# Splitting operands by a rounding copy and one subtraction instead of a mask, with one sum for two norms and an earlier product tile

**Profiler page.** One profiled execution on the slowest core, in us unless ns is written; L12 is line 12 of the kernel. 1 busy time (PEld: TensorE's weight loads), 2 busy tenths in 40 slices (PEclk: granted clock), 3 DMA queues, 4 the chain that ended last, 5 costly groups with the idle time before them and its releaser, 6 DMA issues.

```text
span 2082.7 us, 26295 instructions
## 1 busy us (share of the span) xinstructions
PE 1944.5 (93%) x9054; PEld 1352.6 (65%) x9055; DVE 1277.9 (61%) x2070; ACT 748.7 (36%) x1273; POOL 770.5 (37%) x1231
## 2 busy tenths in 40 slices
PE   7998999999999998998999999999999889898785
PEld 5873467888887785456888888667766567433232
DVE  7566567668843637667667864699974785411113
ACT  4256734334422336663434442321224442111000
POOL 0425766666500103676675630055632020111110
PEclk9999999999999999999999999999999999999898
DMA  4210122322233321112233323333322153599985
GB/s 164 91 64 21 62 91 101 110 95 108 96 103 109 120 87 49 41 61 100 95 109 121 105 94 98 109 112 120 113 81 82 41 213 155 214 368 425 419 366 227
DMA packets 42555, 278.13 MB, mean 134 GB/s; under 512 B 7186, under 2 KB 7570, under 8 KB 20560
## 3 DMA queue, kind: packets, MB, share of 16 engines
q1 hardware_dynamic: 31248, 237.66, 30.9%
q0 software_dynamic: 10192, 27.50, 3.6%
q10 hardware_dynamic: 1008, 11.53, 1.4%
HBM read 262.29 MB, written 23.69 MB: 137 GB/s over the span
## 4 chain that ended last, share of the span: by engine, by line
PE 74%; DVE 12%; DMA 6%; ACT 4%; issue 2%; POOL 1%; SPq 0%; ACTq 0%; POOLq 0%; DVEq 0%
PE bank L942 11%; PE bank L944 11%; PE bank L943 11%; DMA all_slots<-in_experts 4%; PE bank L1157 3%; PE bank L1159 3%; PE bank L1158 3%; PE bank L1438 3%; PE bank L1077 2%; PE bank L1091 2%; PE bank L1189 1%; PE bank L1441 1%; PE bank L1191 1%; PE bank L1190 1%; PE bank L1052 1%
## 5 line engine op out<-in xcount | busy, mean ns | idle before, releaser
L942 PE MATMUL bank<-h_high,w_high 128*128 128x512 f32 x1040 | 407.8, 392 | 10.5 <-ACT h_high L1848 6.4
L944 PE MATMUL bank<-h_high,w_low 128*128 128x512 f32 x1040 | 404.8, 389 | 0.0
L943 PE MATMUL bank<-h_low,w_high 128*128 128x512 f32 x1040 | 404.8, 389 | 0.0
L1703 ACT ACTIVATE w_high<-extra 128x2048 fp32r<-128x2048 f32 (+2 forms) x97 | 169.7, 1749 | 283.0 <-DVE w_low L2210 283.0
L2207 DVE TENSOR_SCALAR extra<-ring 128x2048 int32<-128x2048 int32 (+2 forms) x97 | 110.8, 1143 | 210.3 <-PE bank L944 114.3
L942 PEld LDWEIGHTS bank<-h_high,w_high 128*128 128x128 f32 x1040 | 195.1, 188 | 65.2 <-ACT h_high L1848 8.0
L944 PEld LDWEIGHTS bank<-h_high,w_low 128*128 128x128 f32 x1040 | 195.2, 188 | 40.6
L943 PEld LDWEIGHTS bank<-h_low,w_high 128*128 128x128 f32 x1040 | 195.2, 188 | 39.7
L2210 DVE TENSOR_TENSOR w_low<-ring,extra 128x2048 fp32r<-128x2048 f32 (+2 forms) x97 | 203.9, 2102 | 3.3
L1158 PE MATMUL bank<-act_low,w_high 128*128 128x512 f32 x264 | 102.9, 390 | 0.0
L1832 ACT ACTIVATE work<-bank,par 128x512 f32<-128x512 f32 x88 | 66.1, 772 | 77.3 <-PE bank L944 77.3
(11 more groups left out here) (586 smaller groups left out, 4148.1 us busy)
## 6 DMA issues: line engine op xcount, KB each, us to landing
all_slots<-in_experts SPq DMA_DIRECT2D x29, 2048.0 KB, 18.1
ring<-in_w_ffn_in SPq DMA_DIRECT2D x44, 1024.0 KB, 4.8
all_slots<-in_experts SPq DMA_DIRECT2D x30, 1024.0 KB, 24.0
ring<-in_w_ffn_out SPq DMA_DIRECT2D x32, 704.0 KB, 4.1
ring<-in_w_feature SPq DMA_DIRECT2D x14, 1024.0 KB, 4.8
ring<-in_w_rest SPq DMA_DIRECT2D x9, 1024.0 KB, 4.8
ring<-in_w_out SPq DMA_DIRECT2D x8, 1024.0 KB, 4.9
powers_d<-work POOLq DMA_DIRECT2D x16, 512.0 KB, 3.3
```

The lines of the kernel that those rows point to most:

```text
L942: pe.matmul(dst, high[:, at], h_high[:, k, :], start=p == 0, stop=False)
L943: pe.matmul(dst, high[:, at], h_low[:, k, :], start=False, stop=False)
L944: return pe.matmul(dst, low[:, at], h_high[:, k, :], start=False, stop=p == KD - 1)
L1703: act.activation(w_high[par_][:, lo:words], w_part[par_][:, lo:words], ACT.Copy).then_inc(w_split, 1)
```

**Starting point.**

| what | value |
|---|---|
| time, median of 3 (lowest to highest) | 2083.32 us (2080.16 to 2084.77) |
| profiled execution, and its span | 2084.41 us, 2082.7 us |
| granted TensorE clock, mean | 0.986 |
| TensorE busy | 1944.5 us (93%) |
| VectorE busy | 1277.9 us (61%) |
| ScalarE busy | 748.7 us (36%) |
| GpSimd busy | 770.5 us (37%) |
| masks of weight blocks, VectorE, 97 | 110.8 us, 1143 ns each |
| subtractions of weight blocks, VectorE, 97 | 203.9 us, 2102 ns each |
| copies of weight blocks, ScalarE, 97 | 169.7 us, 1749 ns each |

**Computes.**

```python
for l in range(2):                                   # first block
    proj = rms_norm(x, attn_norm[l]) @ w_in[l]
    ...                                              # three kinds of attention, a norm of each output
    x = x + concat([o_mla, o_diff, o_ch]) @ w_out[l]
    x = x + conv_ffn(rms_norm(x, ffn_norm[l]), ...)  # in-product, width-3 convolution, silu(g) * u, out-product
x = rms_norm(x, final_norm)
h = rms_norm(x, norm_mix_g)                          # second block begins: two norms in a row
q, k, v, f, u_ssm, g_attn, g_ssm = split(h @ w_in)
y_attn = forgetting_attention(q, k, v, f)
y_ssm = s5(u_ssm, ...)                               # state-space scan: B u, recurrence, C state, GELU, GLU
x = x + (sigmoid(g_attn) * (y_attn @ w_proj_attn) + sigmoid(g_ssm) * (y_ssm @ w_proj_ssm)) @ w_out
x = x + hier_moe(rms_norm(x, norm_ffn_g), ...)       # 32 experts, two for each token
```

**Modification.** The mask is gone everywhere: ScalarE first copies the operand itself into the fp32r high part, and VectorE then subtracts that high part from the operand. ScalarE now waits for the arrival of the weights and for the buffer to come free. In a norm's splitting VectorE runs two tiles ahead of the subtraction instead of one. For the two norms in a row one joint sum of squares, scaled by the square root of (final gain squared + eps) and with eps squared added to its mean, gives the factor of the second norm directly; the first norm's own factor is used only later. Of the fill products seven behind these sums become one, and the four behind the first pair of states go. Behind the first pair stand three product tiles instead of two, behind the last one instead of two. ScalarE's loop over the feed-forward tiles is written out. Further edits renumber semaphores and shift where splits stand.

```diff
-MID_OF_PAIR = [range(0, 2)] + [range(3 * p - 1, min(3 * p + 2, FIRST_QK)) for p in range(1, ST // 2)]
+MID_OF_PAIR = [range(3 * p, min(3 * p + 3, FIRST_QK)) for p in range(ST // 2)]
+SPLIT_MID_AT = (1, 2, 3, 4, 6, 7, 8, 10, 11, 12, 14)
...
-            norm_sum(FINAL, bank[7], "norm2", 0, idle=bank[2])
-            norm_sum(FINAL, bank[6], "norm2", 1, part=1)
-            keep_busy(bank[2], 7)
+            norm_sum(FINAL, bank[6], "norm2", 0, part=1, idle=bank[2])
+            norm_sum(FINAL, bank[7], "norm2", 1)
+            keep_busy(bank[2], 1)
...
             for pair in range(0, ST, 2):
-                if pair == 2:
-                    keep_busy(bank[3], 4)
...
-                def split_high(n, par_, words=SLOT, lo=0):
-
-                    act.wait_ge(w_lowered, n + (l * SPLITS + 1))
-                    act.activation(w_high[par_][:, lo:words], w_part[par_][:, lo:words], ACT.Copy).then_inc(w_split, 1)
-
+                def round_weights(n, par_, words=SLOT, lo=0, at=l):
+
+                    act.wait_ge(arrived[n % RING], at * (LAYER_BLOCKS // RING * 16) + 16 * (n // RING + 1))
+                    act.activation(w_high[par_][:, lo:words], ring[n % RING][:, lo:words], ACT.Copy).then_inc(w_rounded, 1)
+
+                if l == 0:
+                    round_weights(0, 0, lo=PLAIN * 2 * P)
+                round_weights(1, 1)
                 act.wait_ge(pe_done, done(l, "norm", 0))
                 root(l * 2)
...
             act.wait_ge(pe_done, done2("norm2", 0))
-            act.activation(sum_tiles[0], bank[7][:], ACT.Ln, scale=1.0 / D, bias=c("eps")).then_inc(final_log, 1)
+            act.activation(sum_tiles[3], bank[6][:], ACT.Ln, scale=1.0 / D, bias=eps_squared).then_inc(final_log, 1)
             act.wait_ge(final_log, 1)
-            act.activation(sum_tiles[1], sum_tiles[0], ACT.Exp, scale=-1.0).then_inc(final_act, 1)
-            act.activation(rstd[:, 1, :], sum_tiles[0], ACT.Exp, scale=-0.5).then_inc(final_act, 1)
-            act.wait_ge(final_step, 1)
-            act.activation(sum_tiles[1], sum_tiles[2], ACT.Ln, scale=1.0 / D, bias=c("eps")).then_inc(final_log, 1)
+            act.activation(rstd[:, 0, :], sum_tiles[3], ACT.Exp, scale=-0.5).then_inc(final_act, 1)
...
-                def mask_and_lower(slot, par_, words, count, lo=0):
-
-                    dve.tensor_scalar(w_part[par_][:, lo:words].bitcast(I32), ring[slot][:, lo:words].bitcast(I32), HIGH_BITS,
-                                      None, ALU.bitwise_and).then_inc(w_masked, 1)
-                    dve.wait_ge(w_masked, count)
-                    dve.tensor_tensor(w_low[slot][:, lo:words], ring[slot][:, lo:words], w_part[par_][:, lo:words],
-                                      ALU.subtract).then_inc(w_lowered, 1)
...
+                def lower(slot, par_, words, count, lo=0):
+
+                    dve.wait_ge(w_rounded, count)
+                    dve.tensor_tensor(w_low[slot][:, lo:words], ring[slot][:, lo:words], w_high[par_][:, lo:words],
+                                      ALU.subtract).then_inc(w_split, 1)
...
-            mix_c()
-            dve.wait_ge(final_act, 2)
-            dve.wait_ge(pe_done, done2("norm2", 1))
-            dve.tensor_tensor(sum_tiles[2], bank[6][:], sum_tiles[1], ALU.mult).then_inc(final_step, 1)
-            dve.wait_ge(final_act, 3)
-            dve.tensor_tensor(rstd[:, 0, :], rstd[:, 1, :], sum_tiles[3], ALU.mult).then_inc(final_step, 1)
-            dve.wait_ge(final_step, 2)
-            for k in range(KD + 1):
+            mix_c_first()
+            dve.wait_ge(final_act, 1)
+            for k in range(KD + 2):
```

More of the change, by code:

```diff
@@ L189, in squares_at @@
 def squares_at(i, k, part=0):
-    return SQUARES_AT[i] + ((2 * k + part) if i == FINAL else k) + 1
+    return SQUARES_AT[i] + ((2 * k + 1 - part) if i == FINAL else k) + 1
 def sums_at(i, k, part=0):
-    return SUMS_AT[i] + ((2 * (k - 1) + part) if i == FINAL else k - 1) + 1
+    return SUMS_AT[i] + ((2 * (k - 1) + 1 - part) if i == FINAL else k - 1) + 1
 def done(l, *name):
@@ L531, in build @@
         y5 = [rstd[:, 0, :], rt_tiles[1]]
-        h2_part = work[:, 0:KD * T].rearrange("p (k t) -> p k t", k=KD)
-        mid_part = [work[:, KD * T + n * SLOT:KD * T + (n + 1) * SLOT] for n in range(2)]
         qk_place = extra[:, 0:8 * T].rearrange("p (c t) -> p c t", c=8)
@@ L1230, in state_outputs @@
                 a_ = pair // 4
+                if pair == 0:
+                    pe.wait_ge(cmixed, 1)
                 pe.wait_ge(rotated, pair + 2)
@@ L1689, in square @@
                     act.wait_ge(summed, sums_at(i, k - 2, part))
-                act.activation(pair[k % 2] if k else acc, x[:, k, :], ACT.Square, scale=c("final_norm", k) if part else 1.0)\
+                act.activation(pair[k % 2] if k else acc, x[:, k, :], ACT.Square, scale=joint_gains[:, k:k + 1] if part else 1.0)\
                    .then_inc(squares, 1)
@@ L1785, in _ @@
                         continue
-                    if t == 1:
-                        split_high(FEATURE_BLOCKS + 1, (FEATURE_BLOCKS + 1) % 2)
+                    if t == 0:
+                        round_weights(FEATURE_BLOCKS + 1, (FEATURE_BLOCKS + 1) % 2)
                     elif t == 2:
                         mla_roots()
-                    elif t == 5:
-                        split_high(BLOCKS_PROJ - 1, (BLOCKS_PROJ - 1) % 2, block_words(BLOCKS_PROJ - 1))
+                    elif t == 4:
+                        act.wait_ge(pe_done, done(l, *last_use(FEATURE_BLOCKS)))
+                        round_weights(BLOCKS_PROJ - 1, (BLOCKS_PROJ - 1) % 2, block_words(BLOCKS_PROJ - 1))
                     if kind == "diff" and t % 2 == 0:
@@ L1811, in _ @@
                     act.activation(orst[n][:], orst[n][:], ACT.Exp, scale=-0.5).then_inc(out_rstd, 1)
-                split_high(BLOCKS_PROJ + 1, 1)
                 for p, k in enumerate(TILE_ORDER[1]):
-                    act.wait_ge(h_lowered, l * (3 * KD) + (KD + p + 1))
-                    act.activation(h_high[:, k, :], h_part[:, k, :], ACT.Copy).then_inc(h_split, 1)
+                    act.wait_ge(out_normed, l * KD + (p + 1))
+                    act.activation(h_high[:, k, :], h[:, k, :], ACT.Copy).then_inc(h_rounded, 1)
+                    if p == 1:
+                        round_weights(BLOCK_OUT + 1, 1)
                 for m in range(KD):
-                    if m % 2 and m // 2 + 2 < BLOCKS_OUT:
-                        split_high(BLOCKS_PROJ + m // 2 + 2, m // 2 % 2)
+                    if m in (1, 3, 5):
+                        act.wait_ge(pe_done, done(l, "w_out", m))
+                        round_weights(BLOCK_OUT + m // 2 + 2, m // 2 % 2, lo=PLAIN * 2 * P if m == 5 else 0)
                     act.wait_ge(x_added, l * (2 * KD) + (m + 1))
                     square(l * 2 + 1, m)
-                    if m == 5:
-                        split_high(SPLIT_FFN, 0, lo=PLAIN * 2 * P)
+                round_weights(BLOCK_FFN_IN + 1, 1)
                 act.wait_ge(pe_done, done(l, "norm", 1))
@@ L1843, in conv_g @@
                     return par[:, bass.ds(j + lo, 1)]
-                split_high(SPLIT_FFN + 1, 1)
                 for p, k in enumerate(TILE_ORDER[2]):
[L1847 to L1858, removed]
+                    act.wait_ge(normed, l * (2 * KD) + (KD + k + 1))
+                    act.activation(h_high[:, k, :], h[:, k, :], ACT.Copy).then_inc(h_rounded, 1)
@@ L1859, in _, with round_acts @@
                 words = block_words(BLOCK_FFN_OUT)
-                def act_high_parts(lo, hi):
+                def round_acts(lo, hi):
                     for n in range(lo, hi):
[L1863 to L1868, removed]
+                        act.wait_ge(ffn_act, l * JF + (n + 1))
+                        act.activation(act_high[n], act_ff[:, n, :], ACT.Copy).then_inc(act_rounded, 1)
@@ L1869, in _ @@
+                for j in range(JF - 2):
+                    conv_tap(j, j % 2, done(l, "ffn_in", j, 0), l * JF + (j - 1) if j >= 2 else None)
+                    round_weights(BLOCK_FFN_IN + j + 2, j % 2)
                     silu(j % 2, l * (2 * JF) + 2 * (j + 1))
-                    act_high_parts(2 * (j - LOOPED), 2 * (j - LOOPED) + 2)
+                    if j >= LOOPED:
+                        round_acts(2 * (j - LOOPED), 2 * (j - LOOPED) + 2)
                 conv_tap(JF - 2, 0, done(l, "ffn_in", JF - 2, 0), l * JF + (JF - 3))
-                split_high(SPLIT_OUT, 0, words)
+                round_weights(BLOCK_FFN_OUT, 0, words)
@@ L1883, in _ @@
+                round_out(1)
+                round_acts(EARLY, ACTS_FIRST)
+                round_out(2)
+                round_acts(ACTS_FIRST, JF - 1)
                 silu(1, l * (2 * JF) + 2 * JF)
-                act_high_parts(JF - 1, JF)
-                out_high(3)
+                round_acts(JF - 1, JF)
+                act.wait_ge(pe_done, done(l, "ffn_half", 0))
+                round_out(3)
```

(92 more changed lines are left out.)

243 lines of the change are left out of this document (95 added, 148 removed).

**After the run.** Faster: a run takes 1.1% less time than it did.

The changed kernel took 2060.7 us (median of four runs, 2058.69 to 2064.21) against 2083.97 us before, a ratio of 0.9894 with a 95% interval of 0.9874 to 0.9913: 23 us faster. The profiled execution took 2064.21 us, its span was 2062.5 us, 20.2 us under the span before.

A forecast was written before the change was run, and what follows sets the result against it. TensorE, busy 93% of the span, was taken to bound the kernel where the change acts. The terms 10 + 7.1 + 3.7 + 1 gave about 22 us saved, so 2061 us, range 2050 to 2073.

The forecast's parts named there:

- Feed-forward norms and w_out: Products' waits for rounded tiles, 6.4 us and w_out's 2.6, plus about 1 us hidden by modelled ends of products: 10 saved.
- Two norms in a row: Second block's start: one joint sum saves 4.0 us, the first tile without a mask 1.1, the first 48 products 2.0.
- The wait for the sums: From first logarithm to first normalised tile 5.3 us becomes about 1.3, 4.0 saved; first tile to first product, 1.1 saved.
- first 48 products: Second block's first products up to the state products: 13.4 us, needing 11.1 at 0.23 us a product; 2.0 saved.
- the fill products removed first: Fill products behind the two norms' sums, 6.17 us for fourteen records, stood in a wait; removing them saves nothing.
- Third product tile behind the first pair of states: Fills TensorE's 1.9 us idle and replaces four fill products of about 1.8 us with necessary work: 3.7 us saved.
- Small waits in the second block: Small waits in the second block were to give 1 us.
- The rival: ScalarE's copies, waiting for weights ahead of roots and exponentials, delay a third of 97 blocks by 1.75 us: 2117 us; slower 0.05.
- the weight masks: VectorE's masks, 110.8 us, mostly run behind products already waiting for something else, so removing them is worth little of that.

**Why the prediction was right, and where its terms were not.**

The forecast was 2061 us, the time 2060.7 us: direction and size held, and the gain does lie in operand splits ahead of products that wait. The main cause of the 23 us is the shorter split, together with the order of ScalarE's copies that came with it: with these alone, without joint sum and third tile, the kernel took 2071.17 us against 2083.82 us for the kernel before beside it, 12.7 us less. With only the activation tiles split the new way it took 2075.11 us and with only the weight blocks 2086.84 us, against 2084.19 us. So the tiles bring 9 us, the weights by themselves cost 3, and some 6 us more appear only with both (up to the last norm 15.0 us together against 10.0 and -0.7 apart). The output projection w_out is such a place: it gains 2.4 us a layer with both, but with tiles alone it gains 0.4 in one layer and loses 1.2 in the other, and with weights alone it loses 2.3 and 2.4. Joint sum and third tile account for the rest: 6.4 us up to the last norm by the traces, 10.5 us by the medians, whose intervals (0.9904 to 0.9953 without them, 0.9874 to 0.9913 with them) overlap. One of the four launches without them took 2063.6 us, at a mean granted clock of 0.987 where the other three had 0.981 to 0.982, so what these two are worth may differ from launch to launch with the clock.

Point by point, in profiled spans, where 22 us were forecast and 20.2 were found:

- **Feed-forward norms and w_out, forecast 10 us**, from TensorE's waits for rounded tiles there, which one step fewer per tile was to take back. Measured 11.5: the w_out stretches fell by 2.4 and 2.5 us, those from the feed-forward norm to the next norm by 3.5 and 3.1. The removed step is only a part of the reason. At w_out, 1.5 us in each layer come from the weight blocks, above all from a copy of 1.93 us that the change moved behind the first two tiles in ScalarE's order: counted from the fill products, the first product starts at 6.39 us in the kernel before, at 7.11 with the step removed and the copy unmoved, at 4.78 with the weight blocks split the new way, the copy moved and the step kept. Behind the feed-forward norms the waits for tiles fell from 6.4 to 3.0 us in two layers, half of what the stretches gained; the other half was not traced. With only the activation tiles split the new way they fell to 3.6 us. But in all three kernels GpSimd's widest operations run beside the tiles there, and VectorE's subtraction of a tile takes up to 1.1 or 1.2 us instead of 0.69. In two runs in which GpSimd's operations fell elsewhere no product waited for a tile, although every tile was masked. So the waits came from the third step and GpSimd together, and the prediction had no term for GpSimd.
- **Two norms in a row, forecast 7.1 us.** Measured 4.7. The wait for the sums fell by 4.2 us against 5.1 forecast. The 2.0 us expected in the first 48 products came out as 0.55. The step that failed was that "the fill products removed first ... save nothing themselves": they cost something when gone. With one fill product instead of seven TensorE stood idle for 1.92 us, the granted clock fell to 0.60 over the next 4.3 us, and the products slowed. With three fill products the 48 products took 11.27 us instead of 12.85, and the gain was 2.1 us as forecast.
- **Third product tile behind the first pair of states, forecast 3.7 us.** Against the kernel before, only 0.8 us were gained between the first state products and the scan's end, since with one tile instead of two behind the last pair TensorE now waits 3.2 us for GpSimd there and its clock falls to 0.53. Against the kernel with the split alone the tile is worth 3.8 us in the profiled launches, because there the two-tile order lost more than before: a 2.37 us wait and 8 us at a clock below 0.6. A size was misread too: fourteen records of fill products were taken for fourteen products, but they are seven of nearly 0.9 us, so the four removed took 3.6 us and not 1.8.
- **Small waits in the second block, forecast 1 us.** Measured 4.7 from the scan's end to the last norm (210.09 to 205.39 us). Three waits ahead of the later products, of 0.92, 1.53 and 0.69 us, are gone; they had been counted too low. The rest was not traced.
- **Left out of the sum.** The first stretch got 1.15 us longer, where the plain products of the first norm took 5.4 us instead of 3.7 behind a 2.4 us wait (granted clock 0.72 from 22 to 28 us), layer 1's attention stretch 0.8 us shorter. Behind the last norm, where nothing was changed, the profiled executions differ by 1.2 us; over all kernels here that end took between 325 and 329 us.
- **The rival, ScalarE's copies holding up a third of the weight blocks for 56 us.** It did not come. Where it was looked at, the copies stand ahead of the roots in ScalarE's order, but ended at 303.9 us in layer 0, before the sum of the norm was ready at 305.0.

That the sum met the time is luck, because its errors cancelled: 3 us too much for the third tile and 2.4 for the norms, against 1.5 and 3.7 us too little elsewhere. The sentence that the weight masks are worth little of their 111 us held for taking them away alone. It does not hold for masks in any place: put back between ScalarE's copy and the subtraction, they cost 40 us.

**What to carry to other kernels.**

Count the steps that stand in a row ahead of a waiting product, and compare VectorE's time for one tile with TensorE's (at w_out 1.8 us with the mask and 1.3 without, against TensorE's 1.4): a removed step pays where VectorE is the slower. Look at what else runs at that moment: here VectorE kept the products behind the feed-forward norm waiting only while GpSimd's widest operations ran, and a copy that stood ahead of the tiles in ScalarE's order cost more at w_out than the step did (1.5 of 2.4 us). When a wait gets shorter or a filler is removed, look at what TensorE does behind the wait: an idle stretch that is left over may cost nearly as much again in slowly clocked products (1.6 us behind 1.92 us here). An operation on an in-order engine costs by where it stands, so putting work back somewhere else does not measure what it cost in its old place; and if the edit shifts another engine's loop, the stretch shows that shift as well.

**What the runs showed of the hardware that I had not expected.**

- Single idle stretches of TensorE of 1.92, 2.37 and 3.2 us, in stages that were otherwise busy, were each followed by a granted clock of 0.53 to 0.60 for 4 to 8 us, while 1.22 us in the kernel before, at the place of the 2.37, was not. The first 48 products then cost 1.6 us more, as the run with three fill products shows. The length of the idle time does not decide alone: in the second block's attention the same wait of 2.36 us was followed by 0.55 in the kernel before and by 1.00 in the changed kernel. Busy times by stretch, before and changed:

```profile
1647.40:1651.00 3.60, 3.60 (x10) 1.31 (x12) 1.31 (x6) 2.17 (x7) 0.00 (x0) 0.55 0.00 0
```

```profile
1631.70:1634.00 2.30, 2.29 (x12) 0.87 (x12) 1.56 (x8) 1.59 (x6) 0.00 (x0) 1.00 0.00 0
```

- The granted clock was still 1.00 in the idle stretches themselves, and lower only in the work behind them.
- VectorE slowed down beside GpSimd. In the traces of all kernels here, the subtraction of a 128x512 tile took 0.68 to 0.69 us with GpSimd idle and 0.83 to 1.23 us beside a GpSimd operation of 128x256 or wider.
